# Half of each expert down product as three single-pass products of split operands

## The edit

Of each down slot the first 128 rows of weights (columns 0 to 1023 of the slot's tile) are split as the up slots are: ScalarE copies them rounded into a new tile `down_high`, VectorE subtracts that from the slot in place. The hidden values of those 128 rows are split too: ScalarE's copy from PSUM becomes two copies, the first of them rounded, and VectorE writes the low part. TensorE makes six single-pass products for this half and leaves the other half in plain fp32. The diff is cut to these parts; left out are three new semaphores for each pass, and a helper of TensorE that is no longer called. The scratch size in the last line makes room for the new tile.

```diff
         work_n = 16888
...
@@ -814,6 +818,15 @@
                     act.activation(up_high[half], ring[:, (moe_first + s + half) % RING, :], ACT.Copy)\
                        .then_inc(m["up_high"], 1)
 
+                def high_down(s, e, i, free):
+
+                    act.wait_ge(m["here"][(moe_first + s) % RING],
+                                e * (16 * EXPERT_ROUNDS) + i * 16 + 16 * ((base + s) // RING + 1))
+                    if free is not None:
+                        act.wait_ge(m["used"], free)
+                    act.activation(down_high[:, :], ring[:, (moe_first + s) % RING, 0:D], ACT.Copy)\
+                       .then_inc(m["down_high"], 1)
+
                 def silu(g, u, free, up_done):
                     act.wait_ge(m["used"], up_done)
                     if not free:
@@ -829,13 +842,17 @@
                         act.wait_ge(m["turned"], g + 1)
                         if not is_first(e, c):
                             act.wait_ge(m["used"], g * 3 + (base - 1))
-                        act.activation(ff_hid[:, u, :], bank(4 + u, 0, T), ACT.Copy).then_inc(m["hid_t"], 1)
+                        act.activation(ff_hid_r[:, u, 0:P], bank(4 + u, 0, P), ACT.Copy)
+                        act.activation(ff_hid[:, u, P:T], bank(4 + u, P, T), ACT.Copy).then_inc(m["hid_t"], 1)
                         if two_on:
                             high(0, 3 * u + 5, e, i, g * 3 + (base + 3))
                         if not is_last(e, c):
                             silu(g + 1, 1 - u, is_first(e, c) and c == 0, g * 3 + (base + 4))
                         if two_on:
                             high(1, 3 * u + 5, e, i, g * 3 + (base + 3))
+                        if not is_last(e, c):
+                            high_down(3 * u + (5 if is_last(e, c + 1 if isinstance(c, int) else 0) else 7), e, i,
+                                      g * 3 + (base + 5))
                         if c == EXPERT_CHUNKS - 2 and not is_last(e):
                             evacuate_tokens(e + 1)
                         if c == EXPERT_CHUNKS - 1:
@@ -853,6 +870,7 @@
                 for half in range(2):
                     high(half, 2, 0, 0, base + 1)
                 silu(0, 0, True, base + 2)
+                high_down(4, 0, 0, None)
                 each_expert(act, visit)
 
...
@@ -1472,21 +1484,28 @@
                             up(0, 3 * u + 2, g + 1, 1 - u)
                         pe.wait_ge(m["hid"], g + 1)
                         if not is_first(e, c):
-                            pe.wait_ge(m["hid_t"], g - 1)
+                            pe.wait_ge(m["hid_low"], g - 1)
                         for j in range(2):
                             last = pe.transpose(bank(4 + u, j * P, j * P + P), ff_mid[:, u, j * P:j * P + P],
                                                 const("ident"))
                         last.then_inc(m["turned"], 1)
                         if not is_last(e, c):
                             up(1, 3 * u + 2, g + 1, 1 - u)
-                        w = slot_here(3 * u + (2 if is_last(e, c) else 4), e, i).rearrange("p (j n) -> p j n", j=2)
-                        pe.wait_ge(m["hid_t"], g + 1)
+                        s = 3 * u + (2 if is_last(e, c) else 4)
+                        at = (moe_first + s) % RING
+                        pe.wait_ge(m["down_low"], g + 1)
+                        pe.wait_ge(m["hid_low"], g + 1)
                         if c == 0 and not is_first(e):
                             pe.wait_ge(m["outs"], e)
-                        for j in range(2):
-                            for b in range(2):
-                                last = mm(bank(b), ff_hid[:, u, j * P:j * P + P], w[:, j, b * 512:b * 512 + 512],
-                                          c == 0 and j == 0, c == EXPERT_CHUNKS - 1 and j == 1)
+                        hid_high, hid_low = ff_hid_r[:, u, 0:P], ff_hid_r[:, 2 + u, 0:P]
+                        for b in range(2):
+                            high, low = down_high[:, b * 512:b * 512 + 512], ring_r[:, at, b * 512:b * 512 + 512]
+                            mm(bank(b), hid_high, high, c == 0, False)
+                            mm(bank(b), hid_high, low, False, False)
+                            mm(bank(b), hid_low, high, False, False)
+                        for b in range(2):
+                            last = mm(bank(b), ff_hid[:, u, P:T], ring[:, at, D + b * 512:D + b * 512 + 512],
+                                      False, c == EXPERT_CHUNKS - 1)
                         last.then_inc(m["used"], 1)
                         if c in (0, 1) and not is_first(e):
                             scatter(e - 1, c)
@@ -1899,6 +1918,18 @@
                     dve.wait_ge(m["up_high"], 2 * g + (half + 1))
                     tt(ring_r[:, at, :], ring[:, at, :], f32(up_high[half]), ALU.subtract).then_inc(m["up_low"], 1)
 
+                def low_down(s, g):
+
+                    at = (moe_first + s) % RING
+                    dve.wait_ge(m["down_high"], g + 1)
+                    tt(ring_r[:, at, 0:D], ring[:, at, 0:D], f32(down_high[:, :]), ALU.subtract)\
+                        .then_inc(m["down_low"], 1)
+
+                def hidden_low(g, u):
+                    dve.wait_ge(m["hid_t"], g + 1)
+                    tt(ff_hid_r[:, 2 + u, 0:P], bank(4 + u, 0, P), f32(ff_hid_r[:, u, 0:P]), ALU.subtract)\
+                        .then_inc(m["hid_low"], 1)
+
                 def tokens_low(e):
                     dve.wait_ge(m["tokens_high"], e + 1)
                     tt(gathered_low.rearrange("p k m -> p (k m)"), pair[:, :],
@@ -1922,6 +1953,7 @@
                     def step(i, u, c):
                         g = e * EXPERT_CHUNKS + i * 2 + u
                         two_on = not (isinstance(e, int) and e == EXPERTS - 1 and c in (EXPERT_CHUNKS - 2, EXPERT_CHUNKS - 1))
+                        hidden_low(g, u)
                         if two_on:
                             low(0, 3 * u + 5, g + 2)
                         if not is_last(e, c):
@@ -1930,6 +1962,8 @@
                             tokens_low(e + 1)
                         if two_on:
                             low(1, 3 * u + 5, g + 2)
+                        if not is_last(e, c):
+                            low_down(3 * u + (5 if is_last(e, c + 1 if isinstance(c, int) else 0) else 7), g + 1)
                         if r == 0 and next_layer < len(plan):
                             if c == EXPERT_CHUNKS - 2:
...
@@ -1959,6 +1993,7 @@
                     for half in range(2):
                         low(half, 2 * g, g)
                 hidden(0, 0, True)
+                low_down(4, 0)
                 each_expert(dve, visit)
                 add(EXPERTS - 1, 0)
...
     arrays = lay_out({k: np.asarray(v) for k, v in inputs.items()}, PLAN)
-    nc = bacc.Bacc("TRN2", target_bir_lowering=False, num_devices=1)
+    nc = bacc.Bacc("TRN2", target_bir_lowering=False, num_devices=1, dynamic_dma_scratch_size=1024)
     make(nc, arrays, PLAN)
     got = run_bass_kernel_spmd(nc, [arrays], core_ids=[0]).results[0]["out_dram"]
```

More of the change, by code:

```diff
@@ L172, in build_program @@
         work_n = 16888
+        down_high = ctx.enter_context(nc.sbuf_tensor("down_high", [P, D], F32R))
         shapes = {"ring": [P, RING, SLOT], "yT": [P, KD, T], "proj": [P, 12, 2, T], "ff_hid": [P, 4, T],
@@ L403, in build_program @@
                 up_low=sem(f"moe_up_low{r}"),
+                down_high=sem(f"moe_down_high{r}"),
+                down_low=sem(f"moe_down_low{r}"),
+                hid_low=sem(f"moe_hid_low{r}"),
                 silu=sem(f"moe_silu{r}"),
@@ L1415, in experts @@
                 m, base = passes[r], (moe_first, 0)[r]
[L1417 to L1421, removed]
                 def gather(e):
```

## What the kernel has to compute

```python
def swiglu(x, w1, w3, w2):
    return (jax.nn.silu(x @ w1) * (x @ w3)) @ w2

def moe_swiglu(x, w_router, w1, w3, w2):
    ...
    logits = (t @ w_router).astype(jnp.float32)
    top_val, top_idx = lax.top_k(logits, TOP_K)
    top_w = jax.nn.softmax(top_val, axis=-1)
    combine = jnp.sum(jax.nn.one_hot(top_idx, N_EXPERTS, dtype=jnp.float32) * top_w[..., None], axis=1)
    out = jnp.zeros_like(t)
    for e in range(N_EXPERTS):
        out = out + combine[:, e:e + 1].astype(t.dtype) * swiglu(t, w1[e], w3[e], w2[e])
```

## Baseline

| | before |
|---|---|
| median of 3 runs | 3087.5 us (3081.46 to 3097.6) |
| the profiled execution | 3077.43 us, span 3075.6 us |
| TensorE busy (PE) | 2828.1 us, 92% |
| VectorE busy (DVE) | 1295.6 us, 42% |
| ScalarE busy (ACT) | 930.7 us, 30% |
| DMA | 654.54 MB, mean 213 GB/s |

### One profiled run, no edit

The page is one execution under the profiler, slowest core; times in us unless marked ns, Lnnn a source line. Parts: engine busy times, 40 slices in busy tenths (PEclk is TensorE's granted clock), DMA queues, the critical chain, the costliest instruction groups (busy, mean ns, idle before and its releaser), DMA issues.

```text
span 3075.6 us, 35927 instructions
## 1 busy us (share of the span) xinstructions
PE 2828.1 (92%) x13790; PEld 2290.4 (74%) x13790; DVE 1295.6 (42%) x1377; ACT 930.7 (30%) x1126; POOL 340.4 (11%) x103
## 2 busy tenths in 40 slices
PE   4999999996799999999999999896799999997999
PEld 3888889875666666666666666685688878886898
DVE  3311234322255555656565655534245433442212
ACT  2200222210144444444444444321132113332321
POOL 0000344100000000000000000001054300000452
PEclk9955999895799999999999999998999999998999
DMA  6433377330178989898988989530157623331442
GB/s 273 151 111 108 143 297 303 119 135 1 55 301 320 357 325 349 339 339 333 340 336 325 352 319 358 219 110 28 45 229 298 263 96 123 110 123 57 149 171 102
DMA packets 89511, 654.54 MB, mean 213 GB/s; under 512 B 9936, under 2 KB 9936, under 8 KB 9936
## 3 DMA queue, kind: packets, MB, share of 16 engines
q1 hardware_dynamic: 77472, 564.17, 49.6%
q10 hardware_dynamic: 11952, 89.12, 7.1%
HBM read 652.20 MB, written 1.05 MB: 212 GB/s over the span
## 4 chain that ended last, share of the span: by engine, by line
PE 72%; issue 17%; POOL 5%; DVE 2%; ACT 2%; DMA 1%; ACTq 0%; POOLq 0%; DVEq 0%
PE bank L1043 71%; POOL ring_rounded L668 4%; DMA consts<-consts_dram 1%; PE bank L1477 1%; DVE work L1620 1%; ACT proj_rounded L814 0%; ACT work L952 0%; DVE proj_rounded L1614 0%; ACT proj_rounded L804 0%; POOL hT L622 0%; DVE ff_hid L1739 0%; DVE xT L1620 0%; ACT work L951 0%; PE bank L1332 0%; DVE rstd L1673 0%
## 5 line engine op out<-in xcount | busy, mean ns | idle before, releaser
L1614 DVE TENSOR_TENSOR ring_rounded<-ring,hT_rounded 128x2048 fp32r<-128x2048 f32 x112 | 256.8, 2293 | 449.5 <-ACT hT_rounded L814 449.5
L1043 PE MATMUL bank<-proj_rounded 128*128 128x512 f32 (+1 forms) x1376 | 444.9, 363 | 0.0
L1043 PE MATMUL bank<-hT,ring 128*128 128x256 f32 x1856 | 418.0, 387 | 10.2 <-ACT hT L712 10.2
L1043 PE MATMUL bank<-ring,ff_hid 128*128 128x512 f32 x896 | 403.2, 593 | 14.8 <-issue 14.3
L1043 PEld LDWEIGHTS bank<-hT,ring 128*128 128x128 f32 x1856 | 359.8, 195 | 67.5 <-issue 18.6
L1043 PE MATMUL bank<-hT_rounded,proj_rounded 128*128 128x512 f32 x896 | 339.1, 440 | 15.0 <-DVE proj_rounded L1614 8.0
L1043 PE MATMUL bank<-ring_rounded,proj_rounded 128*128 128x512 f32 x896 | 351.0, 392 | 0.0
L1043 PEld LDWEIGHTS bank<-ring,ff_hid 128*128 128x128 f32 x896 | 169.1, 189 | 186.7 <-issue 178.6
L1043 PEld LDWEIGHTS bank<-proj_rounded 128*128 128x128 f32 x1376 | 262.1, 191 | 33.5
L1043 PE MATMUL bank<-yT_rounded,ring_rounded 128*128 128x256 f32 x960 | 273.9, 285 | 0.0
L1614 DVE TENSOR_TENSOR ring_rounded<-ring,proj_rounded 128x2048 fp32r<-128x2048 f32 x112 | 256.6, 2291 | 6.8 <-ACT proj_rounded L814 2.1
(11 more groups left out here) (253 smaller groups left out, 3489.2 us busy)
## 6 DMA issues: line engine op xcount, KB each, us to landing
ring<-stream_dram SPq DMA_DIRECT2D x537, 1024.0 KB, 4.8
work<-stream_dram ACTq DMA_DIRECT2D x80, 1024.0 KB, 9.4
consts<-consts_dram ACTq DMA_DIRECT2D x1, 2212.0 KB, 35.0
params<-params_dram ACTq DMA_DIRECT2D x1, 1870.5 KB, 7.4
xT<-x_dram ACTq DMA_DIRECT2D x1, 1024.0 KB, 28.5
out_dram<-xT SPq DMA_DIRECT2D x1, 1024.0 KB, 3.9
```

Of the source, the lines that this page charges most:

```text
L1043: return pe.matmul(o, lhsT=a, rhs=b, start=start, stop=stop, skip_group_check=True)
L1614: return dve.tensor_tensor(o, a, b, op)
```

## Forecast, written ahead of the run

The prediction took TensorE to set the pace in the expert stage. A gain of 36 us less losses of 14 and 12 us at the changes of expert made 10 us less, 3078 us, range 3052 to 3097.

## On the chip

| | before | after |
|---|---|---|
| median of 8 runs | 3085.04 us | 3100.19 us |
| profiled execution | 3077.43 us, span 3075.6 | 3089.64 us, span 3087.8 |
| first to last transposes of the experts | 868.8 to 1963.8: 1095.0 us | 860.5 to 1972.0: 1111.5 us |

What follows compares the result with a forecast made beforehand.

Steps and rivals of the forecast that it cites:

- The gain in each chunk: Down product on TensorE: six single passes (1.40 us) replace four fp32 records (1.72 us), 0.32 us less per chunk, 36 us.
- The strongest argument for a slower kernel: Between transpose and down product, small copies and subtractions stall TensorE about 0.2 us in every chunk: 3100 us; slower 0.12.
- Half of the chances: Whole kernel: chance 0.50 for a time within 0.5% of before, beside 0.38 faster and 0.12 slower.
- The idle time at the change of expert: At 7 changes of expert, TensorE waits longer for tokens (14 us) and for the small subtraction (12 us).
- 14 us for the tokens: Change of expert: ScalarE's new copy delays the next tokens' evacuation, 2 us at each of 7 changes.
- 12 us for the first down product of the next expert: Behind the change of expert: VectorE's small subtraction queues after modulation parts, perhaps 1.8 us more each, 12 us in all.
- The sum: Whole kernel: 36 us gained, less 14 and 12 us lost at changes of expert, 10 us less, 3078 us.

## Review

### Why the prediction was wrong

The forecast was 3078 us, 10 us less than before; measured were 3100.19 us, 15 us more.

The main cause: at each of the seven changes of expert TensorE now stands still twice for about 3.5 and 4 us, where it did for 1.2 and 2.1, and behind the longer stalls it works at 1.2 GHz for some microseconds. With only the order of ScalarE's work at these places turned round, tokens ahead of the new copy and the modulation load behind the copies of the chunk, the changed kernel took 3038.79 us instead of 3100.19, and the granted clock of the expert stage (1000 to 1900 us) went from 0.96 back to 1.00.

**The gain in each chunk was right in kind and a little too small.** The forecast was 0.32 us in each of 112 chunks, 36 us, from 0.43 us for an fp32 record (two to a product) and 0.233 us for a single pass. A middle chunk went from 9.21 to 8.82 us, 0.39 us, or 43.7 us in all, and nothing in it waits for the new copies and subtractions. The strongest argument for a slower kernel, a stall of 0.2 us in every chunk, named 3100 us, but that stall did not happen: that its time was met is luck. Half of the chances stood on a time within 0.5%, and 0.49% lies just within; that is luck too, as a larger gain and a far larger loss than forecast nearly cancel. The Trainium skill ("FP8 and Floating Point Precision", TensorE Precision Notes) says that a true fp32 product makes four passes. The trace comes near it: two records of 0.43 us are as long as 3.7 single passes of 0.233 us, so three passes in their place are cheaper, but by little.

**The idle time at the change of expert was nearly right.** The forecast was 14 us for the tokens, since ScalarE's new copy waits for the end of the down product and stands ahead of them, and 12 us for the first down product of the next expert. Measured were 16.2 us (24.2 less 8.0) and 13.7 (28.0 less 14.3). With the gain of 43.7 us these would still leave a kernel that is 14 us faster. The reason for the second was only half seen. I laid it to the new subtraction, which stands behind VectorE's modulation parts; but ScalarE's copies of the hidden values were held too, by a load of modulation weights at the head of that step, which waits for the same parts and then takes 1.36 us to issue. With that load moved behind the copies the stall fell from 28.0 us in all to 12.0, and the kernel to 3062.3 us.

**The step that failed is that a stall was counted as its idle time alone.** The stage of the experts grew by 16.5 us in the profiled executions; 29.9 us of idle time less 43.7 us of gain would have made it 13.8 us shorter. About 30 us are left, or 4.3 us for each change of expert, and the rows show where. At one change of expert the twelve products behind the first stall took 5.28 us (1405.76 to 1411.04) for 2.89 before, 2.39 us more, and the six single passes behind the second took 2.70 us (1427.22 to 1429.92) for 1.36 in a middle chunk, 1.34 us more, with slow fp32 products after them. Over the whole stage the changed kernel's trace has TensorE at work for 62.7 us at the lower level, where the kernel before has none; at half the clock that is an estimated loss of 31 us. The lower clock thus cost about as much as the growth of the stalls. The sum had no term for it. The stalls that it counted, 1.16 and 2.07 us in the expert stage, had left the clock at 1.00. But the trace of the kernel before does show it elsewhere: behind each of its 20 stalls of 3.3 us and more, all outside these changes of expert, TensorE worked at the lower level, as behind the 4.55 us just after the expert stage (granted clock 0.50). The page "TensorE: Matmul & The Clock Gate" of the Trainium skill (HAM oscillation — how this bites in real kernels) describes this: when TensorE waits too long between groups of products, its clock is throttled to half rate, and the work behind each such gap starts slow. This case agrees: a single pass took 0.44 and 0.45 us behind the stalls of 3.46 and 4.00 us, and 0.23 elsewhere.

**That the longer stall brings the lower clock is shown, not argued.** With the tokens' order alone turned back, one change of expert had a first stall of 1.52 us with the clock behind it at 1.00, while the second stayed at 3.96 us and 0.50; with the load alone moved it was the reverse, 3.46 us and 0.50, then 1.69 us and 1.00. With the rounded copy alone added to the kernel before, whose products are the old ones, the first stall was 3.46 us, the clock behind it 0.50, and the time 3107.83 us, 22 us more. Against the changed kernel the two orders gave 28 and 38 us by themselves and 61 together, so they nearly add up and do not stand in for each other.

What stays open: the second stall was 14.3 us in all in the kernel before, 28.0 after, and 12.0 with the load moved, so some 2 us of idle time of the 38 us lie beyond what the change had cost. What the same move gives to the kernel before was not tried.

### What to carry to other kernels

When a change puts work into the order of a helper engine, follow that order through the steps that are not like the others (the last chunks of an expert, the first of the next), since a copy that costs nothing in most of 112 chunks can hold up what TensorE waits for in seven of them. When a stall of TensorE grows, look through the whole profile, not the one stage alone, for what the clock did behind stalls of the new length, and count the work behind it at that clock: here the clock cost as much as the growth of the stalls. And where a wait that only some steps have stands at the head of an in-order engine's step, try it at the end first: the two moves here changed no instruction, only its place, and gave 61 us.

### What the runs showed of the hardware

Behind the stalls of TensorE between 1.07 and 2.10 us at the changes of expert, 49 in the profiled executions of these six kernels, the granted clock stayed at 1.00 but for two (of 1.82 and 2.08 us); behind the 35 between 3.44 and 4.17 us it fell but for one (of 3.46 us). Elsewhere in the kernel before, three of six stalls of 1.98 us (2122 to 2167 us) were followed by the lower clock as well. So the length of a stall alone does not settle whether the clock falls. How long it stays low differs from one stall to the next: behind a stall of 3.46 us the twelve products took 4.26 us in one kernel and 5.28 in another, for 2.89 at the upper level. So one size of stall has no fixed price.
